# A two-layer hybrid decoder step: sample attention in column pairs, sample pads by ScalarE, and the low weight halves of the scanned steps made by an adding transfer

## What was changed

1. Sample attention: two column quarters take turns, matmul by matmul (`pair`), in two score steps (quarters 0 and 6) and two value steps (13 and 18); the turns move to 10 and 20. Scores go to the PSUM tile `px`; ScalarE releases `acc` early.
2. Pads: in `evac` ScalarE writes the four new tokens of each sample from PSUM (`pad`); GpSimd writes the conv state rows once for each step (`pad_states`); the conv tail is stored from `raw` itself (`store_tail`) and not from a copy.
3. Low parts: for the 41 units of `ADDED` in each layer (units 27 to 67) ScalarE writes the negated high part into `wring_parts` right behind `whi`, and GpSimd issues a transfer from HBM that adds the same weights to it (`low_added`). TensorE waits for the transfer as well (`w_added`). The first step's GpSimd list gets one more plain `low`.
4. VectorE runs `conv(3)` ahead of `decay_states`.

Below, the diff, cut.

```diff
+ADDED = range(U_GRP + 6 + AHEAD, U_MRG + 2)
...
 NEW_AT = 20

-SAMPLE_K_AT = (0, 1, 2, 3)
-SAMPLE_TURN_AT = 7
-SAMPLE_V_AT = (9, 10, 13, 14)
-SAMPLE_OUT_AT = 16
+SAMPLE_K_AT = (0, 6)
+SAMPLE_TURN_AT = 10
+SAMPLE_V_AT = (13, 18)
+SAMPLE_OUT_AT = 20
...
+    for j, (slot, use, *added) in enumerate(units):
         pe.wait_ge(w_split[slot], use + 1)
+        if added:
+            pe.wait_ge(w_added[slot], added[0])
         for kk in range(KT):
             cols = slice(kk * P, (kk + 1) * P)
...
-    def sample_scores(bb):
+    def sample_scores(half):
+        if half == 0:
+            pe.wait_ge(pt_done, 16 * L + 17)
             pe.wait_ge(qzs_ready, L + 1)
-        out = acc[buf][32 * bb:32 * bb + 32, :]
-        for half in range(2):
-            b = 2 * bb + half
-            pe.wait_ge(c_loaded[b % 4], 64 * L + 16 * (b // 4) + 16)
-        terms = [(b, p) for b in (2 * bb, 2 * bb + 1) for p in range(2)]
+        for k in range(4):
+            pe.wait_ge(c_loaded[k], 64 * L + 16 * half + 16)
+        pair = (2 * half, 2 * half + 1)
+        terms = [(k, p) for k in range(2) for p in range(2)]
         for g, lo, n in ((1, 0, SEQ), (0, SEQ, P), (2, SEQ + P, P)):
-            for b, p in terms:
-                mm = nc.tensor.matmul(out[:, lo:lo + n], qzs[:, g, p, b, :],
-                                      cring[:, b % 4, p * KEYS + lo:p * KEYS + lo + n],
-                                      start=(b, p) == terms[0], stop=(b, p) == terms[-1])
-        mm.then_inc(c_used, 1)
+            for t, (k, p) in enumerate(terms):
+                for bb in pair:
+                    b = 2 * bb + k
+                    mm = nc.tensor.matmul(px01[32 * bb:32 * bb + 32, lo:lo + n], qzs[:, g, p, b, :],
+                                          cring[:, b % 4, p * KEYS + lo:p * KEYS + lo + n],
+                                          start=t == 0, stop=t == 3)
+                    if g == 2 and t == 3:
+                        mm.then_inc(c_used, 1)
         for g in range(3):
-            for b, p in terms:
-                mm = nc.tensor.matmul(out[:, KEYS + g * TS:KEYS + (g + 1) * TS], qzs[:, g, p, b, :],
-                                      qkvT[:, 6 + 2 * g + p, SEQ:T],
-                                      start=(b, p) == terms[0], stop=(b, p) == terms[-1])
-        if bb == 3:
+            for t, (k, p) in enumerate(terms):
+                for bb in pair:
+                    mm = nc.tensor.matmul(
+                        px01[32 * bb:32 * bb + 32, KEYS + g * TS:KEYS + (g + 1) * TS],
+                        qzs[:, g, p, 2 * bb + k, :], qkvT[:, 6 + 2 * g + p, SEQ:T],
+                        start=t == 0, stop=t == 3)
+        if half == 1:
             mm.then_inc(acc_done, 1)

...
-    def sample_values(bb):
+    def sample_values(half):
...
+        for k in range(4):
+            pe.wait_ge(c_loaded[k], 64 * L + 32 + 16 * half + 16)
+        for k in range(2):
             for j in range(6):
-                mm = nc.tensor.matmul(out, ptz[:, half, j, 32 * bb:32 * bb + 32],
-                                      cring[:, b % 4, j * 256:(j + 1) * 256],
-                                      start=False, stop=half == 1 and j == 5)
-        mm.then_inc(c_used, 1)
+                for bb in pair:
+                    mm = nc.tensor.matmul(X[3][32 * bb:32 * bb + 32, 0:256],
+                                          ptz[:, k, j, 32 * bb:32 * bb + 32],
+                                          cring[:, (2 * bb + k) % 4, j * 256:(j + 1) * 256],
+                                          start=False, stop=k == 1 and j == 5)
+                    if k == 1 and j == 5:
+                        mm.then_inc(c_used, 1)

...
+    hi = nc.scalar.activation(whi[:, slot, :], whole[:, slot, :], ACT.Copy)
+    if u in ADDED:
+        act.drain()
+        hi = nc.scalar.activation(wlo[:, slot, :], whi[:, slot, :].bitcast(F32), ACT.Copy, scale=-1.0)
+    hi.then_inc(w_hi[slot], 1)
...
     b = (base + k) % 2
+    if pad is not None:
+        nc.scalar.activation(pad, acc[b][:, 512 + HT - TS:512 + HT].rearrange("p (b t) -> p b t", b=NB), func)
     nc.scalar.activation(halves(out), two(acc[b]), func, **kw).then_inc(acc_free[b], 1)
...
+    act.sem_inc(acc_free[T_SMP % 2], 1)
...
         def conv_init(q):
-            act.wait_ge(spad_ready, 4 * c + q + 1)
+            if q == 0:
+                act.wait_ge(spad_ready, c + 1)
...
             if s is not None:
                 if k < 4:
                     act.wait_ge(conv_done, 4 * c - 4 + k + 1)
+                if k == 0:
+                    act.wait_ge(cout_st, 16 * c)
                 elif k == 4:
                     act.wait_ge(zs_done, s + 1)
             out = raw[:, k, PAD:SAMPLE] if k < 4 else rawz[:, k - 4, :]
-            evac(L, T_GRP, 3 * g, k, unit0 + k, rounds, out, ACT.Copy, scale=1.0 if k < 4 else 0.5)
+            pad = (raw[:, k, SAMPLE:RAWW].rearrange("p (b t) -> p b t", b=NB)[:, :, PAD:] if k < 4 else None)
+            evac(L, T_GRP, 3 * g, k, unit0 + k, rounds, out, ACT.Copy, pad, scale=1.0 if k < 4 else 0.5)
+            act.drain()
...
-    b = T_SMP % 2
     dve.wait_ge(acc_done, COUNTED * L + N_SMP + 1)
-    nc.vector.tensor_tensor(sc_s, acc[b][:, 0:SKEYS], mask_s, ALU.add).then_inc(acc_free[b], 1)
+    nc.vector.tensor_tensor(sc_s, px01[:, 0:SKEYS], mask_s, ALU.add)
...
             norm_scale()
+            conv(3)
             decay_states()
-            conv(3)
             silu(3)
             add_states()
...
+def low_added(L, u):
+    pool.wait_ge(w_hi[slot], use + 1)
+    pool.dma_start(wlo[:, slot, :], row(A["wst"], L * UNITS + u, "u p n -> (u p) n").bitcast(F32R),
+                   accum_op=ALU.add).then_inc(w_added[slot], 16)
+    pool.sem_inc(w_split[slot], 1)
...
-    def pad_of(g, q):
+    def pad_states(g):
-
-        hold(pool, acc_free[q % 2], read_of(L, T_GRP, 3 * g, q))
-        pad = raw[:, q, SAMPLE:RAWW].rearrange("p (b t) -> p b t", b=NB)
-        pool.tensor_copy(pad[:, :, PAD:], raw[:, q, PAD + SEQ:SAMPLE].rearrange("p (b t) -> p b t", b=NB))
-        pool.tensor_copy(pad[:, :, 0:PAD], cst[:, bass.ds(4 * g + q, 1), :].rearrange(
-            "p a (b t) -> p (a b) t", b=NB))
-        pool.tensor_copy(cout[:, q, :], raw[:, q, SAMPLE - 35:SAMPLE])
+        if g > 0:
+            hold(pool, conv_done, 4 * c)
+        pool.tensor_copy(raw[:, :, SAMPLE:RAWW].rearrange("p q (b t) -> p q b t", b=NB)[:, :, :, 0:PAD],
+                         cst[:, 4 * g:4 * g + 4, :].rearrange("p q (b t) -> p q b t", b=NB))
         pool.drain().then_inc(spad_ready, 1)
-        if q == 3:
-            pool.dma_start(row(A["cout"], c, "o p q n -> (o p) q n"), cout).then_inc(cout_st, 16)
+
+    def store_tail(g):
+
+        hold(pool, acc_free[3 % 2], read_of(L, T_GRP, 3 * g, 3))
+        pool.dma_start(row(A["cout"], L * GROUPS + g, "o p q n -> (o p) q n"),
+                       raw[:, :, SAMPLE - 35:SAMPLE]).then_inc(cout_st, 16)
...
         if projects:
-            hold(pool, cout_st, 16 * (L * GROUPS + g))
+            pad_states(g)
...
+        if last in ADDED:
+            low_added(L, last)
+        elif not projects:
+            low(L, last)
         if projects:
-            pad_of(g, 0)
-            for h in range(2):
-                hold(pool, t_done, 5 * s + h + 3)
-                low_half(L, u + AHEAD, h)
-            pad_of(g, 1)
-            hold(pool, m_ready, 5 * s + 5)
-            for h in range(2):
-                low_half(L, u + 1 + AHEAD, h)
+            low_added(L, u + AHEAD)
+            low_added(L, u + 1 + AHEAD)
         hold(pool, h_ready, 4 * s + 4)
         pool.dma_start(row(A["hout"], s, "o p n -> (o p) n"), hst).then_inc(h_st, 16)
         if projects:
...
             load_decay(g, L * GROUPS + g)
-            pad_of(g, 2)
-            for h in range(2):
-                low_half(L, u + 2 + AHEAD, h)
-            pad_of(g, 3)
-            hold(pool, rs_spread, s + 1)
-            for h in range(2):
-                low_half(L, u + 3 + AHEAD, h)
+            low_added(L, u + 2 + AHEAD)
+            store_tail(g)
+            low_added(L, u + 3 + AHEAD)
         hold(pool, h_st, 16 * s + 16)
...
         if projects:
-            hold(pool, post_ready, 4 * (L * GROUPS + g) + 4)
-            for h in range(2):
-                low_half(L, u + 4 + AHEAD, h)
+            low_added(L, u + 4 + AHEAD)
```

45 lines of the change are left out of this document (16 added, 29 removed).

## What the kernel has to compute

```python
# DEPTH = 2 layers, D_MODEL = 1024; 512 prompt tokens and 8 x 4 sample tokens; all float32
proj = x @ w_in                       # z, xBC, dt, q, k, v and two gates
xbc  = silu(causal_depthwise_conv(xBC, conv_buf, width=4))   # samples: conv_buf is given
y, h = ssd_chunked(...)               # 32 heads in 8 groups, chunks of 128; samples start from state_ssm
y    = group_rms_norm((y + d_skip * xs) * silu(z))
o    = dilated_attention(q, k, v)     # 12 heads: (window, dilation) (128,1), (512,4), (2048,16)
                                      # samples: 8 caches of 512 + 128 + 128 keys and values each
merged = gate_ssm * (y @ w_ssm_br) + gate_attn * (o @ w_attn_br)
x = layer_norm(alpha * x + merged @ w_o)
x = layer_norm(alpha * x + square(relu(x @ w_up)) @ w_down)
# returned: x, the new k / v rows, the last conv rows, the scan states
```

## The kernel as it stood

| | us |
|---|---|
| median of 3 runs | 2818.69 |
| the profiled execution | 2816.02 |
| its span, first to last instruction | 2814.3 |
| TensorE busy | 2623.7 (93%) |
| VectorE busy | 1240.3 (44%) |
| ScalarE busy | 1056.6 (38%) |
| GpSimd busy | 1066.7 (38%) |
| mean granted TensorE clock | 0.971 |

### One profiled run, no edit

The page is one execution under the profiler, slowest core; times in us unless marked ns, Lnnn a source line. Parts: engine busy times, 40 slices in busy tenths (PEclk is TensorE's granted clock), DMA queues, the critical chain, the costliest instruction groups (busy, mean ns, idle before and its releaser), DMA issues.

```text
span 2814.3 us, 52103 instructions
## 1 busy us (share of the span) xinstructions
PE 2623.7 (93%) x21394; PEld 2466.6 (88%) x21408; DVE 1240.3 (44%) x1907; ACT 1056.6 (38%) x1540; POOL 1066.7 (38%) x825
## 2 busy tenths in 40 slices
PE   7989899999799989999999897999997999999997
PEld 7966788888699989999999567888887999899997
DVE  4350677787611442021344407778875115310213
ACT  3251456555422253132242405555553222531322
POOL 4311344444333344343353013444443333543441
PEclk9999999999899999999999998999998999999999
DMA  4224233333222222222222242333331222222221
GB/s 142 82 103 157 82 116 128 121 120 117 86 90 81 84 75 83 89 89 84 83 91 78 106 150 97 124 124 120 110 139 66 79 87 85 75 83 89 87 85 70
DMA packets 66796, 278.65 MB, mean 99 GB/s; under 512 B 8272, under 2 KB 8336, under 8 KB 60224
## 3 DMA queue, kind: packets, MB, share of 16 engines
q1 hardware_dynamic: 51264, 182.74, 19.0%
q0 software_dynamic: 15360, 93.47, 9.1%
HBM read 247.10 MB, written 29.07 MB: 98 GB/s over the span
## 4 chain that ended last, share of the span: by engine, by line
PE 82%; DVE 8%; ACT 4%; POOLq 2%; DVEq 1%; issue 1%; DMA 1%; POOL 1%; ACTq 0%; SPq 0%
PE acc L412 22%; PE acc L413 21%; PE acc L415 21%; DVE region L1440 3%; POOLq L1791 2%; PE px L677 2%; PE acc L642 2%; PE px L735 1%; PE acc L457 1%; PE px L747 1%; DVE region L1558 1%; DVE region L1552 1%; PE acc L835 1%; PE px L604 1%; PE px L711 1%
## 5 line engine op out<-in xcount | busy, mean ns | idle before, releaser
L412 PE MATMUL acc<-xhi,whi 128*128 128x272 f32 x3552 | 994.8, 298 | 5.6 <-ACT region L892 3.3
L1693 POOL TENSOR_TENSOR wring_parts<-wring,whi 128x1024 fp32r<-128x1024 f32 x254 | 620.1, 2443 | 945.4 <-ACT whi L885 930.6
L413 PE MATMUL acc<-xlo,whi 128*128 128x272 f32 x3552 | 963.3, 290 | 0.0
L415 PE MATMUL acc<-xhi,wring_parts 128*128 128x272 f32 x3552 | 739.3, 289 | 0.0
L412 PEld LDWEIGHTS acc<-xhi,whi 128*128 128x128 f32 x3552 | 674.2, 190 | 28.1 <-issue 20.5
L413 PEld LDWEIGHTS acc<-xlo,whi 128*128 128x128 f32 x3552 | 673.9, 190 | 3.0
L885 ACT ACTIVATE whi<-wring 128x1024 fp32r<-128x1024 f32 x340 | 358.8, 1056 | 831.2 <-DMA wring<-in_wst 723.0
L415 PEld LDWEIGHTS acc<-xhi,wring_parts 128*128 128x128 f32 x3552 | 558.8, 189 | 0.0
L412 PE MATMUL acc<-region_parts,whi 128*128 128x272 f32 x1792 | 488.7, 290 | 15.1 <-DVE big_parts L1616 8.0
L413 PE MATMUL acc<-big_parts,whi 128*128 128x272 f32 x1536 | 419.4, 291 | 0.0
L415 PE MATMUL acc<-region_parts,wring_parts 128*128 128x272 f32 x1792 | 371.4, 289 | 0.0
(11 more groups left out here) (236 smaller groups left out, 2872.0 us busy)
## 6 DMA issues: line engine op xcount, KB each, us to landing
wring<-in_wst SPq DMA_DIRECT2D x340, 512.0 KB, 3.3
region<-scratch_ac POOLq DMA_DIRECT2D x16, 1088.0 KB, 6.7
region<-in_st POOLq DMA_DIRECT2D x16, 1024.0 KB, 5.2
out_stout<-region POOLq DMA_DIRECT2D x16, 1024.0 KB, 4.8
big<-in_kc POOLq DMA_DIRECT2D x16, 768.0 KB, 5.9
big<-in_vc POOLq DMA_DIRECT2D x16, 768.0 KB, 5.6
out_kv<-region POOLq DMA_DIRECT2D x2, 3264.0 KB, 10.8
region<-in_x SPq DMA_DIRECT2D x8, 272.0 KB, 5.0
```

The source lines that it names most:

```text
L412: nc.tensor.matmul(o, w_hi_, hi, start=first, stop=False)
L413: nc.tensor.matmul(o, w_hi_, lo, start=False, stop=False)
L415: mm = nc.tensor.matmul(out[:, 512 * h:512 * h + HT], w_lo_, parts(h)[0], start=False, stop=last)
L1693: pool.tensor_tensor(wlo[:, slot, :], whole[:, slot, :], whi[:, slot, :].bitcast(F32), ALU.subtract)\
```

## Timing with the edit

Change in run time: -2.3%.

The changed kernel took **2754.38 us** (median of 4 runs, 2753.7 to 2756.43), the kernel before beside it 2820.11 (median of 4, 2814.87 to 2821.91): a ratio of 0.9771, 95% interval 0.9754 to 0.9788. The profiled execution took 2754.57 us, span 2752.9; 61.4 us less than the one profiled before. Lines have moved: L642 is now L652, L671 L685, L711 L728, L771 L788, L1022 L1047, L1057 L1086, L1440 L1468, L1452 L1480, L1547 L1575, L1558 L1586; GpSimd's whole subtraction is L1721, its adding transfer L1728, its drain behind the pad L1813.

A forecast was written before the change was run, and what follows sets the result against it. TensorE, 82% of the chain, was taken as the bound: only less work, shorter waits or more clock help. 2816.0 - 28 (sample attention) - 34 (steps) = 2754, plus 2.7, given as 2756 us; range 2736 to 2774, chance 0.68.

The forecast's parts named there:

- The steps: 14 scanned steps that project: 27 us from VectorE's list ending 1.95 us sooner, 7 from clock drops gone; 34 us.
- Rival 1: Scanned steps: ScalarE becomes the bound, or GpSimd's issues hold VectorE as its subtractions did; 2784 us, chance 0.18.
- The cause I named for the wait at L771: Scanned steps: ScalarE's square ran behind conv_init(2), which waited 3.52 us for GpSimd's pad; 0.4 us of TensorE's wait left.
- Sample attention: Per layer 24.8 saved by pairs, -4.0 cache, -6.0 later turn, +0.3 copies and pad, -0.9 clock: 14.2; 28 us in two.
- the waits for the cache: Sample attention: slots come free together, so second scores piece waits 1.1 us, second values piece 2.9; 4.0 a layer.
- the lower clock behind them: Sample attention: one clock drop of 1.8 us behind the values wait in half the layers; 0.9 us a layer.
- Rival 4: Sample attention: cache later than four loads alone, both waits 3 us longer, clock drops in both layers; 2770 us, no own chance.
- The adding transfer: Low halves in scanned steps: each has 11 to 14 us before its unit's first matmul, so it lands in time; cost zero.
- the slower rival: Scanned steps: adding transfers above 5.4 us each bound the step; at 7 us each 2877 us, chance 0.07.
- a sign of being wrong: Profile after: steps above 53 us, ScalarE without gaps, DMA share above 0.7, or adding transfers landing above 11 us.
- the offset: Whole kernel: the median of the runs stands 2.7 us above the profiled execution, added to 2754.
- the signs that I had named for being right: Profile after: among others, steps of 51.5 us, L771's waits under 10 us in all, no TensorE wait behind an adding transfer.

The follow-up runs named there:

- The one-line experiment: Kernel before, with the decays' load issued behind the step's third pad in GpSimd's list instead of ahead of it: 2826.32 us, ratio 1.0029.
- each half of a change: Changed kernel with GpSimd's held half subtractions instead of adding transfers: 2806.99 us; changed kernel with GpSimd making the pads again, adding transfers kept: 2801.58 us.

## Afterwards

### Why the prediction was right

**The steps**, forecast 34 us, measured 35.5. By the steps of the working, in the step from 618.00 (all times from its start; forecast in brackets): ScalarE's square at 33.4 (33.4), the gate ready at 33.3 (33.3), VectorE's third silu at 41.0 (41.1), the end of the addition at 51.4 (51.5), the step 51.53 (51.5):

```profile
658.96 0.69 DVE L1475 SCALAR_TENSOR_TENSOR region<-region 128x512 f32<-128x512 f32 x1 [3.18 <-ACT region L1053]
...
661.17 2.68 DVE L1468 SCALAR_TENSOR_TENSOR region<-region,par 128x600 f32<-128x600 f32 x3
...
667.10 2.28 DVE L1586 TENSOR_TENSOR region<-region,px 128x2048 f32<-128x2048 f32 x1
```

No lower clock is left in the twelve whole steps behind the first of a layer, as forecast (four had it). But the 35.5 hold two misses of opposite sign. TensorE waited 5.0 us for adding transfers, forecast as nothing; and the other gains came to more than was counted: the first steps of the layers fell by 3.6 and 3.0 us (59.24 to 55.61, 59.09 to 56.06) and not by 1.95, and the clean step of the working, 53.54, was among the shortest before, where the eight of twelve at full clock took 53.8 on average. (One sum of the working is off by 0.2: it gives 689.6 and not 689.4 for the tanh, 41.3 into the step; measured 40.9.) Rival 1 is out: ScalarE is busy 37.78 of the 51.53 us.

The cause I named for the wait at L771, the late pad, was right for the instruction and not for what stood behind it: not GpSimd's slow work but its drain, which waits for a landing; and even that was not the cost by itself. The one-line experiment shows that with GpSimd still subtracting, taking that wait away gains nothing: it cost 8.6 us. The forecast came out because the change takes both the pad's wait and the subtractions away, and the sum had both gone; that neither is worth anything without the other stood nowhere in the prediction.

**Sample attention**, forecast 28 us, measured 23.8. Half of this was right to a tenth: pairs overlap fully, 5.37 us (5.3), and the idleness ahead of the first scan is 17.3 (17). The mis-sized terms, per layer: the new keys' matmuls overlap as well, 0.93 and not 1.7, plus 1.5 in two pieces; the waits for the cache are 5.0 (layer 0) and 4.6 (layer 1) and not 4.0; the lower clock behind them costs 3.4 and 2.7 and not 0.9; the first convolution meets a subtraction, 5.40 against 2.69, where before it was the second that did (4.68), 0.7 more. The clock is the term that was mis-sized most: I had counted one fall in half the layers, and there were three in four waits. Rival 4, a later cache, is what happened in small: the two waits of a layer together came to 0.6 to 1.0 us more than forecast, and not to 6. The release in halves shows these waits and falls to be worth 15 us in two layers.

**The adding transfer**, forecast at no cost. A step is not bound by it, and the slower rival is out: 9.0 points of the engines' 2752.9 us (below), over 82 transfers, are 3.0 us of all 16 engines each, where the rival needed more than 5.4. A clean step says the same: 0.72 of 51.53 us is 37.1, against 18.7 before, or 3.1 for each of six. The working had 1.3, at most 2.6, so 0.65 of the engines at most; the measured 0.72 is above the 0.7 that I had named as a sign of being wrong, and no harm came of it. The page's DMA issues and queues:

```profile
wring<-in_wst SPq DMA_DIRECT2D x340, 512.0 KB, 3.3
wring_parts<-in_wst POOLq DMA_DIRECT2D x82, 512.0 KB, 6.6
...
out_stout<-region POOLq DMA_DIRECT2D x16, 1024.0 KB, 7.6
```

```profile
q1 hardware_dynamic: 51264, 182.74, 20.0%
q0 software_dynamic: 27424, 136.47, 18.1%
```

Q0 had 93.47 MB and 9.1% before. The added 43.0 MB cost 9.0 points, 4.8 MB a point; the plain queue moves 182.74 / 20.0 = 9.1 MB a point: an adding transfer takes 1.9 times the time of its bytes. The Trainium skill's rule of two reads (Collectives: The Full Stack, "The bandwidth ceiling: the fold count and why AG ≠ RS ≠ AR"), stated there for the reduce step of ring collectives, says two, and the trace agrees, for a transfer from HBM to SBUF. What failed is the sentence that each transfer has 11 to 14 us of room. The state's store beside them lands after 7.6 us (4.8 before), and the load and the drain stand behind it. The first one of a step, for unit 2, which begins 21.3 us into the step, was issued not by 9 us but at 14.2 (374.33 in the step from 360.11) and landed at 19.7; in the three long steps it was issued at 16.7 to 18.3 and landed at 22.7 to 23.7. TensorE waited 1.2 to 2.3 us each time, 5.0 in all. The pad moved ahead of the load shows that these are the whole of it (5 us back).

**The last steps** and the offset: 2.1 us were won outside these stretches, against 0; the runs' median stands 0.2 below the profiled execution, where I had added 2.7. These two, the 1.5 us more in the steps and the 4 less in the sample attention leave 2754.4 against the 2756 forecast: the closeness owes something to misses of opposite sign. Of the signs that I had named for being right, two failed in size: L771's waits came to 13.0 us and not under 10, and TensorE did wait for adding transfers.

### What to carry to other kernels

A wait between two engines may be holding a third one's work back from a place where it would do harm: before counting it as gain, ask what it releases and which instruction that will meet; here each half of a change lost time by itself (18 and 22 us in the steps), and both together won 35. When slots of a ring come free together, the next loads come late together; giving each back at its own last use cost nothing and was worth 15 us, some 6 of them in the clock that TensorE lost behind three of four waits of 1.5 to 3.1 us. And a drain on GpSimd is better placed ahead of its long transfers than behind them (5 us here), unless its waiting keeps a subtraction off an instruction that counts.

### What the runs showed of the hardware

- GpSimd's drain ends only when the transfers GpSimd itself issued have landed: 0.13 us after a plain load's landing (682.09 to 682.22), 0.3 after an adding one (660.47 to 660.76), 0.45 to 0.49 after the state loads of the changed kernel, where with no transfer and no subtraction under way it takes 0.5 to 0.85. ScalarE's wait for such drains was 211 us in one kernel.
- An adding transfer of 512 KB from HBM to SBUF lands after 6.6 us (5.2 to 9.4), a plain one after 3.3, and GpSimd spends 0.94 us (mean of 82) on issuing it against 0.53 to 0.57 for plain ones of 768 KB to 1 MB.
- A subtraction of GpSimd can stop a VectorE instruction until it ends (0.69 us became 2.69, 1.29 became 3.53); issuing four transfers beside a convolution did not slow it.
- Plain float32 matmuls on two different column quarters, issued in turn, overlap fully: 48 records in the 5.37 us of 24, and 48 of 32 columns in 0.93 us, where 24 took 0.92.
